# Feature products in groups of four matmuls, not two, from the first solve on

### Which function is being tuned?

```python
proj = h @ w_in                                   # the feature products are a part of this
...
amat = lmat + jnp.eye(CHUNK)                      # unit lower triangular, one per chunk and head
sol = triangular_solve(amat, rhs, lower=True, unit_diagonal=True)
...
def step(s, xs):                                  # the scan over the chunks, in order
    qg_c, kg_c, u_c, w_c, qk_c, gl_c = xs
    v_new = u_c - jnp.einsum('nhcd,nhde->nhce', w_c, s)
    o = (jnp.einsum('nhcd,nhde->nhce', qg_c, s)
         + jnp.einsum('nhij,nhje->nhie', qk_c, v_new))
    s = s * gl_c[..., None, None] + jnp.einsum('nhcd,nhce->nhde', kg_c, v_new)
    return s, o
```

### Which lines change?

The yield in the middle of a slot is left out for all slots whose planned time lies at or behind that of the first solve. By the plan these are slot 3 of block 7 and all later ones, 29 slots, of which 24 lie between the first solve and the end of the last. The planned time of a slot's first half does not change; its second half comes right behind it. The instructions themselves are the same, and so are the orders of the other engines.

```diff
     def slot(j, k):
 
         return filled((SLOTS * j + k) * STEP - (8 if j else k / 2))
+
+    def solving(j, k):
+
+        return slot(j, k) >= solve_at(0)
...
                 for kk in range(k % 2 * KD // 2, (k % 2 + 1) * KD // 2):
-                    if kk % 4 == 2:
+                    if kk % 4 == 2 and not solving(j, k):
                         yield slot(j, k + 0.5)
                     ins = nc.tensor.matmul(ps[:, 4 + n % 2, :], wbuf[:, wb, kk, f * P:(f + 1) * P], hT[:, kk, half_ * W:(half_ + 1) * W],
                                            start=(kk == 0), stop=(kk == KD - 1))
```

### What did one profiled run look like?

How to read it: one execution, slowest core, us unless ns; L and a number is a source line. 1 busy time by engine, 2 the same in 40 slices (tenths; PEclk the granted TensorE clock), 3 DMA queues, 4 the chain that set the end, 5 groups by cost and what they waited for, 6 DMA issues and landing times.

```text
span 1322.7 us, 20474 instructions
## 1 busy us (share of the span) xinstructions
PE 1242.5 (94%) x7131; PEld 635.1 (48%) x7131; DVE 673.5 (51%) x961; ACT 294.7 (22%) x650; POOL 436.7 (33%) x232
## 2 busy tenths in 40 slices
PE   6999999999989989999968887878999999999998
PEld 3444444455445444545535453334666644444443
DVE  3666305758878697684536653824442232543010
ACT  3111103333334433333312120001122221110000
POOL 1122203745444445444446654425441100000000
PEclk9999999999999999999989999998999999999999
DMA  7231508785875885877978998897778486242221
GB/s 232 93 109 38 165 0 276 232 257 171 274 259 171 263 277 176 268 244 229 312 217 279 288 309 304 288 264 239 232 241 265 146 271 234 82 150 69 91 64 64
DMA packets 171226, 269.28 MB, mean 204 GB/s; under 512 B 30010, under 2 KB 70849, under 8 KB 169964
## 3 DMA queue, kind: packets, MB, share of 16 engines
q1 hardware_dynamic: 148548, 216.83, 52.4%
q10 hardware_dynamic: 22576, 51.16, 10.8%
HBM read 221.66 MB, written 46.43 MB: 203 GB/s over the span
## 4 chain that ended last, share of the span: by engine, by line
PE 73%; SPq 10%; DVE 8%; issue 4%; DMA 3%; POOL 1%; ACT 1%; ACTq 0%; DVEq 0%; POOLq 0%
PE ps L1771 27%; PE ps L1686 9%; PE ps L2042 8%; PE ps L2067 8%; PE ps L1794 3%; PE ps L1821 3%; PE ps L1854 2%; SPq L496 2%; SPq L499 2%; PE ps L1883 2%; PE ps L1886 1%; SPq L437 1%; PE ps L1834 1%; DVE qkv L1357 1%; DMA work<-in_cache_v 1%
## 5 line engine op out<-in xcount | busy, mean ns | idle before, releaser
L1771 PE MATMUL ps<-hT,wbuf 128*128 128x512 f32 x1152 | 543.3, 607 | 0.0
L1771 PEld LDWEIGHTS ps<-hT,wbuf 128*128 128x128 f32 x1152 | 206.8, 193 | 202.3 <-issue 197.8
L767 POOL TENSOR_TENSOR prod<-work,qB 128x1024 f32<-128x1024 f32 x64 | 165.4, 2586 | 199.8 <-DMA work<-in_cache_k 119.1
L767 POOL TENSOR_TENSOR prod<-kbuf,qB 128x1024 f32<-128x1024 f32 x64 | 154.9, 2425 | 146.8 <-DVE sc L1311 70.5
L1311 DVE TENSOR_REDUCE sc<-prod 128x16 f32<-128x1024 f32 x128 | 154.2, 1211 | 46.6 <-POOL prod L767 45.9
L1686 PE MATMUL ps<-wbuf,hT 128*128 128x512 f32 x384 | 167.9, 595 | 0.3 <-ACT qkv L864 0.3
L1686 PEld LDWEIGHTS ps<-wbuf,hT 128*128 128x128 f32 x384 | 72.1, 190 | 87.7 <-issue 86.7
L2067 PE MATMUL ps<-hT,work 128*128 128x512 f32 x256 | 110.3, 592 | 0.0
L1794 PE MATMUL ps<-work,pr 128*2 128x128 f32 x2048 | 71.6, 274 | 16.3 <-DMA work<-in_cache_v 8.3
L2042 PE MATMUL ps<-qkv,wbuf 128*128 128x512 f32 x192 | 84.2, 593 | 0.0
L1794 PEld LDWEIGHTS ps<-work,pr 128*2 128x2 f32 x2048 | 45.3, 84 | 76.2 <-issue 55.8
(11 more groups left out here) (353 smaller groups left out, 1294.9 us busy)
## 6 DMA issues: line engine op xcount, KB each, us to landing
work<-in_cache_v SPq DMA_DIRECT2D x256, 256.0 KB, 3.5
kbuf<-in_cache_k SPq DMA_DIRECT2D x128, 256.0 KB, 3.3
work<-in_cache_k SPq DMA_DIRECT2D x128, 256.0 KB, 3.5
wbuf<-in_w_main ACTq DMA_DIRECT2D x10, 2048.0 KB, 12.2
feat_dram<-qkv ACTq DMA_DIRECT2D x20, 512.0 KB, 4.8
qkv<-in_x_prompt SPq DMA_DIRECT2D x16, 512.0 KB, 5.0
feat_dram<-fst ACTq DMA_DIRECT2D x32, 256.0 KB, 4.3
gsp<-work SPq DMA_DIRECT2D x12, 512.0 KB, 4.9
```

Of the source, the lines that this page charges most:

```text
L767: nc.gpsimd.tensor_tensor(prod[:, p % 4:p % 4 + 2, :], kpair[u], qB[:, j % 2:j % 2 + 1, :].to_broadcast([P, 2, W]), ALU.mult).then_inc(s[" ...
L1771: ins = nc.tensor.matmul(ps[:, 4 + n % 2, :], wbuf[:, wb, kk, f * P:(f + 1) * P], hT[:, kk, half_ * W:(half_ + 1) * W], start=(kk == 0), s ...
```

### How fast was the old version?

| what | us |
|---|---|
| time, median of 3 runs | 1328.33 (1324.12 to 1330.24) |
| the profiled execution's own time | 1325.04 |
| its span | 1322.7 |
| TensorE busy (share of the span) | 1242.5 (94%) |
| VectorE, ScalarE, GpSimd busy | 673.5, 294.7, 436.7 |
| feature products (L1771), 1152 instructions | 543.3, mean 607 ns |

### What happened to the run time?

New time over old: 1.0083, so slower.

| | before | after |
|---|---|---|
| median, us | 1328.8 (6 runs, 1324.12 to 1330.49) | 1338.57 (6 runs, 1335.27 to 1340.37) |
| ratio after to before | | 1.0083 (95% interval 1.0065 to 1.0101) |
| span of the profiled execution, us | 1322.7 | 1337.2 |
| first solve step begins at, us | 897.93 | 898.52 |
| first product of the up projection begins at, us | 1089.26 | 1103.79 |

The kernel became 0.83% slower. The two executions reach the first solve step within 0.6 us of each other and take the same time behind the feature products. The stretch between, in which the change acts, is 13.94 us longer.

A forecast was written before the change was run, and what follows sets the result against it. TensorE was taken to bound the kernel where the change acts; 15.8 us of new idle against 3 us saved gave net about 12 to 13 us, a little absorbed: 1340 us, between 1332 and 1347.

The forecast's parts named there:

- The gap between the first and the second solve step: Without its pair, TensorE idles some 0.8 us until ScalarE's second copy ends, in 7 chunks: 5.6 us.
- The gap between r and vn: Without the pair hiding VectorE's subtraction, 1.0 us of idle each in the 6 chunks from the third on: 6 us.
- The gap in front of og (the transposes of the normed output) and the fourth solve step: Without its pair, TensorE waits for the copy and a late og: 0.6 us each in 7 chunks, 4.2 us.
- Fewer changes of tile shape: Feature pairs behind wide matmuls run shorter than behind narrow ones: 0.1 to 0.2 us for some 22 merges, 3 us saved.
- The forecast's other side: Copies and subtractions answer fast enough that steps hardly stall; only the 3 us saving left, 1325 us; within 0.5%: 0.19.

### Why was the prediction right?

The forecast was 1340 us, between 1332 and 1347, slower by 0.9%; 1338.57 us, slower by 0.83%, was measured. Its reason was the right one, and the main cause of the outcome is this: TensorE was the bound of the stretch (busy for 25.00 of 25 us in one part of it, and for 22.14 with the change), a pair of feature matmuls stood in most gaps between the dependent steps of the solve and the scan, and joining two pairs left three such gaps empty in most of the 8 chunks. TensorE's waits in the solves and scans rose from 1.1 to 12.9 us. That the lost filler is the cause, and not the size of the groups, was shown by a kernel with the same groups of four set into other gaps: it waited for none of these steps except once for 0.5 us, and took 1328.83 us, ratio 0.9997 to the kernel before.

Term by term, as read from one traced execution of each kernel:

- **The gap between the first and the second solve step**: 5.6 us forecast (0.8 us in 7 chunks), 5.04 measured (0.72 in 7). Right. The end of ScalarE's second copy in the trace before, set against the start of the pair that hid it, gave the size. The 0.1 us that the forecast allowed from the end of a copy to the next matmul had no row behind it; 0.05 us behind ScalarE and 0.14 us behind VectorE were measured.
- **The gap between r and vn** (two products of the scan, with a subtraction on VectorE between them): 6 us forecast (1.0 us in 6 chunks), six waits of 0.87 us measured, 5.2 us, and about 6.5 us when the time is read from start to start. Right. With only these slots in one piece the kernel took 1334.38 us, ratio 1.0037.
- **The gap in front of og (the transposes of the normed output) and the fourth solve step**: 4.2 us forecast (0.6 us in 7 chunks), 2.16 measured. This term was mis-sized. It took one number for all chunks, but og's delay isn't constant: in four chunks VectorE and GpSimd had work for the samples to do in the middle of og's chain, in the last three og was ready in time, and in the second chunk nearly the whole wait had been there before. With only these slots in one piece the kernel was not slower but a little faster, ratio 0.9978 (0.9960 to 0.9996), because the group of four ahead of og covers og's whole delay as long as a pair still stands between the first two steps.
- **Fewer changes of tile shape**: 3 us forecast. The feature products took 1.13 us less in all; without the 1.27 us that one group of them lost to the lower clock it would be 2.4 us. Right in size, but one-sided: the other scan steps took some 0.8 us more, mostly where they now stand behind matmuls of another shape.
- **The clock**: not in the forecast. After the new waits of the second chunk the granted clock was 0.66 over 4 us, and r and a group of feature products took 1.7 us longer in the traced execution.

So the mechanism was right, and the closeness of the total is in part luck. In the traced pair, which differs by 13.94 us, the og term was 2 us too dear, and the clock and the steps of another shape, which the forecast left out, stand against it with 1.7 and 0.8 us. By the medians the change cost 9.8 us where the forecast had 11.7 (1340 less 1328.33), 1.9 us too much. Whether the fall of the clock belongs to every execution is not shown.

The terms don't add one by one. With only the slots of the first gap in one piece the kernel took 1340.65 us, as long as with all three kinds: in the second chunk TensorE then came to og 2.91 us early and fell to the lower clock. With that chunk's slot left split, the time was 1332.23 us, ratio 1.0022, and the second chunk took 4.1 us less; of the 9.2 us between the two losses some 3 us stay open. What one empty gap costs depends on what the next gaps still hold.

The forecast's other side, in which the copies and the subtraction answer fast enough and only the saving is left, did not come about: behind the step in front stand two copies of 0.27 us each, or a subtraction of 0.69 us, and from the start of that step to the start of the next it took 1.09 us with the copies and 1.93 us with the subtraction.

The Trainium skill (PSUM — Partial Sum Buffer, Engine vs sequencer instructions) says that matmuls start and complete in program order. The trace agrees: in none of the waits did a feature product that stands behind the waiting step start before it.

### What carries over to other kernels?

When an engine with a fixed order is full because independent work stands between dependent steps, count gaps, not work: each gap needs a piece that is at least as long as the answer of the other engine, read from the end of the step to the end of the copy that releases the next one. Joining pieces is free only where the gaps that stay empty have no one to wait for; here the same groups of four cost 10 us in one set of gaps and nothing in another. Try such a change gap by gap, since one early arrival may move a wait on to the next step, and the clock may fall behind it.

### What did the runs show of the hardware that was not expected?

**The clock fell after short waits.** In the second chunk of the kernel after, TensorE waited twice, 0.65 and 1.21 us, and then the granted clock was 0.66 over the next 4 us. In the kernel before it waited once at the same place, 1.11 us, and the clock stayed at 1.00. In the later chunks of the kernel after, waits of 0.65 and 0.87 us brought no fall in that execution. Of the seven traced executions two show a fall in the second chunk, and they are the two in which TensorE waited there twice (0.65 us and then 1.21 or 2.91 us); three with one wait of about 1.1 us and two with none stayed at full clock there. The length of the waits alone doesn't settle it: just in front of the up projection all seven wait about 0.7 us for VectorE, and the clock was 1.00 there before and after, but 0.76 over 7 us in a kernel that sets the same groups of four into other gaps.

**A small VectorE operation took as long as a GpSimd product.** In og's chain VectorE has a product of only 128x4 elements. These rows of the kernel after are of VectorE and GpSimd:

```profile
924.43 2.30 DVE L1498 TENSOR_TENSOR sm<-sm 128x4 f32<-128x4 f32 x1
...
1081.03 0.14 DVE L1498 TENSOR_TENSOR sm<-sm 128x4 f32<-128x4 f32 x1
```

```profile
924.36 2.35 POOL L771 TENSOR_TENSOR prod<-work,qB 128x1024 f32<-128x1024 f32 x1
```

The product takes 0.14 us late in the kernel, where no GpSimd instruction runs beside it, and 2.30 us where a GpSimd product of 2.35 us does; both end at 926.7 us. Beside a GpSimd product of 1.04 us, at 1017.18 us, it took 0.99 us. The Trainium skill (GPSIMD Engine Reference, Specifications) says that GpSimd shares its SBUF interfaces with VectorE and contends with VectorE instructions that have two SBUF inputs, as this one has. The trace agrees, and here the small instruction waited out nearly the whole large one.
